# An early load of w_query, a gather ring of six slots, and another order of the row turns in a hybrid decoder step

## The edit

Part 3 of `w_query` gets a place of its own, that of the two buffers `w_hi`, which are ring slots too, and is loaded when the output projection is done. Parts 4 to 7 follow into the three buffers as heads 0, 1, 2 and 4 finish. The first 36 gathers use six ring slots; the two slots that hold part 3 join once head 3 is done. Of the six, three lie over `x2T` and wait until all rows are turned, where before five were free at once. TensorE turns the rows of tiles 1 and 2 ahead of the rest of query 0, ScalarE copies all of tile 1 before it takes the root for tile 0, and VectorE looks for the keys, pairs and experts of block 1 after dots 7, 8 and 9 of block 0, not after 2, 4 and 6.

```diff
-        ring_at = ([at_act + 3 * size([P, D])] + [at_w + s * size([P, D]) for s in (2, 3, 0, 1)]
-                   + [at_tok + s * size([P, D]) for s in range(3)])
+        ring_at = ([at_act + 3 * size([P, D])] + [at_w + s * size([P, D]) for s in (2, 3)]
+                   + [at_tok + s * size([P, D]) for s in range(3)] + [at_w + s * size([P, D]) for s in (0, 1)])
-        wq_at = (at_qk + size([P, D]), at_raw + two, at_raw)
-        wq = [sb_at(f"wq{h}", [P, KT, 2 * P], F32, wq_at[h % 3]) for h in range(PH)]
+        wq_at = (at_qk + size([P, D]), at_raw + two, at_raw, at_w, at_qk + size([P, D]), at_raw + two, at_raw,
+                 at_qk + size([P, D]))
+        wq = [sb_at(f"wq{h}", [P, KT, 2 * P], F32, wq_at[h]) for h in range(PH)]
-        slot_of = [n % RING for n in range(len(order_of))]
+        FEW = 6
+        slot_of = [n % FEW if n < 6 * FEW else (n - 6 * FEW) % RING for n in range(len(order_of))]
-            for h in range(3, PH):
-                sp.wait_ge(mm_done, B_QRY + 2 * (h - 3) + 2)
+            sp.wait_ge(mm_done, B_QRY)
+            load_query(3)
+            for h, older in ((4, 0), (5, 1), (6, 2), (7, 4)):
+                sp.wait_ge(mm_done, B_QRY + 2 * older + 2)
                 load_query(h)
-                    if slot_of[n] in (5, 6, 7):
+                    if slot_of[n] in (3, 4, 5):
                         pool.wait_ge(x2_turned, 12)
+                    if slot_of[n] >= FEW:
+                        pool.wait_ge(mm_done, B_QRY + 8)
-            rows_out(1, 0)
+            for j in range(4):
+                rows_out(1, j)
             act.wait_ge(ms_done, 2)
             a.activation(root[:, 0:1], mean_sq[:, 0:1], ACT.Sqrt).then_inc(rt_done, 1)
-            query_out(B_QRY)
             act.wait_ge(rs_done, 2)
             soft_exp(0, P, rstd[:, 0:1])
-            for j in range(1, 4):
-                rows_out(1, j)
-            query_out(B_QRY + 1)
             for j in range(4):
                 rows_out(2, j)
             act.wait_ge(x2_read, 12)
             act.sem_inc(ss_done, 1)
+            query_out(B_QRY)
+            query_out(B_QRY + 1)
-                        if s == 2:
+                        if s == 7:
                             keys_of(1)
-                        if s == 4:
+                        if s == 8:
                             pairs_of(1)
-                        if s == 6:
+                        if s == 9:
                             experts_of(1)
-                        if s == 12:
+                        if s == 13:
                             row_scale((1, 2), 2)
+            for t in (1, 2):
+                for j in range(4):
+                    turn_rows(t, j)
             rest_query(0)
-            turn_rows(1, 0)
             rest_query(1)
-            for j in range(1, 4):
-                turn_rows(1, j)
-            for j in range(4):
-                turn_rows(2, j)
```

## The computation

```python
def peer(h, w_query, sub_keys, expert_u, expert_v):      # h = rmsnorm(x2, norm2_g)
    q = (ht @ w_query).reshape(T, PEER_HEADS, 2, DQ_HALF)  # 8 heads, w_query 2048 x 2048 f32
    s1 = jnp.einsum('thd,nd->thn', q[:, :, 0], sub_keys[0])
    s2 = jnp.einsum('thd,nd->thn', q[:, :, 1], sub_keys[1])
    v1, i1 = lax.top_k(s1, 16); v2, i2 = lax.top_k(s2, 16)
    cand = (v1[..., :, None] + v2[..., None, :]).reshape(T, PEER_HEADS, 256)
    top, pos = lax.top_k(cand, 16)
    idx = ...                                   # rows of expert_u and expert_v, 2048 f32 each
    u = jnp.take(expert_u, ib, axis=0)
    w = gb * jax.nn.gelu(jnp.einsum('thkd,td->thk', u, xb), approximate=False)
    vg = jnp.take(expert_v, ib, axis=0)
    return jnp.einsum('thk,thkd->td', w, vg)
```

## Baseline

| what | before |
|---|---|
| median of 3 runs | 2310.61 us |
| profiled execution, its time and its span | 2312.01 us, 2310.3 us |
| mean granted TensorE clock | 0.87 |
| busy PE, DVE, ACT, POOL | 1790.9, 1603.8, 597.4, 937.3 us |
| chain that ended last | PE 51%, DMA 30%, POOL 8%, DVE 7%, issue 3% |
| `dot` on VectorE (L1489), mean of 256 | 2290 ns |
| matmuls of `weigh` on TensorE (L1909), mean of 1008, four per gather | 837 ns |

### One profiled run, no edit

One profiled execution on the slowest core, in us unless ns is written; L12 is line 12 of the kernel. 1 busy time (PEld: TensorE's weight loads), 2 busy tenths in 40 slices (PEclk: granted clock), 3 DMA queues, 4 the chain that ended last, 5 costly groups with the idle time before them and its releaser, 6 DMA issues.

```text
span 2310.3 us, 24016 instructions
## 1 busy us (share of the span) xinstructions
PE 1790.9 (78%) x9239; PEld 1275.8 (55%) x9239; DVE 1603.8 (69%) x2046; ACT 597.4 (26%) x897; POOL 937.3 (41%) x736
## 2 busy tenths in 40 slices
PE   8999999999999999958776665656545456756565
PEld 8999999999999999835443222222212122122222
DVE  5544556646555554497787888789788887688766
ACT  5333555545545544410110000001000010010001
POOL 2000110110111101257575656657676665566653
PEclk9999999999999999979897777777777777877778
DMA  9876877887878776699999999999999999999997
GB/s 249 212 191 200 231 228 244 246 246 211 255 211 253 218 226 203 236 418 423 423 427 427 427 427 427 427 427 402 427 428 427 427 427 427 428 418 426 427 427 328
DMA packets 433958, 781.58 MB, mean 338 GB/s; under 512 B 39104, under 2 KB 353368, under 8 KB 365736
## 3 DMA queue, kind: packets, MB, share of 16 engines
q0 software_dynamic: 89424, 597.80, 62.0%
q1 hardware_dynamic: 342800, 179.97, 27.7%
q10 hardware_dynamic: 1624, 2.31, 0.3%
HBM read 756.74 MB, written 23.35 MB: 338 GB/s over the span
## 4 chain that ended last, share of the span: by engine, by line
PE 51%; DMA 30%; POOL 8%; DVE 7%; issue 3%; ACT 0%; DVEq 0%; SPq 0%; POOLq 0%; ACTq 0%
DMA ring<-in_expert_v,idx_all 26%; PE bank L1732 12%; PE bank L1733 12%; PE bank L1734 12%; PE bank L1909 10%; POOL ring L709 8%; DVE ring L1489 2%; DMA ring<-in_expert_v,idx_s 2%; DVE x_tok L1508 1%; PE bank L1888 1%; DMA ring<-in_expert_u,idx_all 1%; PE bank L1844 1%; PE bank L1931 1%; PE bank L1825 1%; DMA ring<-in_expert_u,idx_s 1%
## 5 line engine op out<-in xcount | busy, mean ns | idle before, releaser
L1909 PE MATMUL bank<-ring,diag 128*128 128x512 f32 x1008 | 679.4, 837 | 473.9 <-DMA ring<-in_expert_v,idx_all 392.2
L1909 PEld LDWEIGHTS bank<-ring,diag 128*128 128x128 f32 x1008 | 263.1, 274 | 879.2 <-issue 790.1
L1489 DVE CUSTOM_DVE_ANT_0 ring<-ring,xn_tok 128x2048 f32<-128x2048 f32 x256 | 583.7, 2290 | 213.3 <-DMA ring<-in_expert_u,idx_all 207.9
L1732 PE MATMUL bank<-act_hi,w_hi 128*128 128x264 f32 x2272 | 654.4, 288 | 3.0 <-DVE w_lo L1089 3.0
L1733 PE MATMUL bank<-act_lo,w_hi 128*128 128x264 f32 x2272 | 645.2, 284 | 0.0
L1734 PE MATMUL bank<-act_hi,w_lo 128*128 128x264 f32 x2272 | 645.1, 284 | 0.0
L1089 DVE TENSOR_TENSOR w_lo<-raw,w_hi 128x2048 fp32r<-128x2048 f32 x142 | 325.6, 2293 | 318.9 <-ACT w_hi L742 318.2
L709 POOL DMA_INDIRECT ring<-in_expert_u,idx_all x256 | 425.0, 1660 | 271.2 <-DVE w_all L1489 86.9
L709 POOL DMA_INDIRECT ring<-in_expert_v,idx_all x256 | 380.7, 1487 | 278.0 <-PE bank L1909 210.9
L1732 PEld LDWEIGHTS bank<-act_hi,w_hi 128*128 128x128 f32 x2272 | 429.2, 189 | 22.2 <-issue 18.6
L1733 PEld LDWEIGHTS bank<-act_lo,w_hi 128*128 128x128 f32 x2272 | 429.4, 189 | 1.7 <-issue 1.7
(11 more groups left out here) (314 smaller groups left out, 1142.8 us busy)
## 6 DMA issues: line engine op xcount, KB each, us to landing
raw<-in_w_in SPq DMA_DIRECT2D x129, 1024.0 KB, 6.8
s_ring<-in_state_gla POOLq DMA_DIRECT2D x64, 256.0 KB, 5.8
out<-s_ring POOLq DMA_DIRECT2D x64, 256.0 KB, 5.8
raw<-in_w_out SPq DMA_DIRECT2D x16, 1024.0 KB, 5.9
wq<-in_w_query SPq DMA_DIRECT2D x8, 2048.0 KB, 24.7
v_row<-v_samples POOLq DMA_DIRECT2D x32, 256.0 KB, 6.0
ring<-in_expert_u,idx_all POOLq DMA_INDIRECT x256, 13.7
ring<-in_expert_v,idx_all POOLq DMA_INDIRECT x256, 13.7
```

Of the source, the lines that this page charges most:

```text
L1489: v.tensor_tensor_reduce(ring[k][:], ring[k][:], xn_tok[:, b // PH, :], 1.0, 0.0, ALU.mult, ALU.add, w_all[:, b * TOPK + s:b * TOPK + s + ...
L1732: mm(out, hi_, act_hi[:, k, :], start=(k == 0), stop=False)
L1909: ins = mm(bank[sum_bank(t) + j][:], diag[nth % N_DIAG][:], ring[k][:, j * 512:(j + 1) * 512], start=first, stop=stop)
```

## Measured

The kernel needs nearly the same time, 0.16% less.

The changed kernel took 2306.45 us, the median of 20 runs (2305.16 to 2312.3); in the same comparison the kernel before took 2310.72 us (2309.53 to 2311.63). The ratio is 0.9984, with a 95% interval of 0.9978 to 0.9990: faster by 4.3 us by the medians, and by 2.3 to 5.1 us by the interval.

What follows compares the result with a forecast made beforehand. The prediction took the kernel as bound by its DMA engines from the first gather on, at 427 GB/s. Its sum was 2310.6 - 4.9 (part 3 moved) + 0.7 (short gaps) = 2306.4 us, between 2304.9 and 2309.8 us.

Steps and rivals of the forecast that it cites:

- the early load: Part 3 of w_query, 2.10 MB, moves from behind the first gather to 940 to 957 us, where engines idle: 4.9 us gained.
- Six slots cost little: Six ring slots for the first 36 gathers should nearly do; 0.7 us lost to short gaps, above all where TensorE weighs.
- The key search was counted as worth nothing: Key search moved to dot 7 fills waits of 12.71 us (VectorE) and 12.51 us (GpSimd), hidden behind queued transfers: no gain.
- as long as the transfers never run dry: From the first gather on, an engine's wait costs nothing under this condition; no separate size given.
- The early row turns were counted on to free slots 3 to 5 in time: At the ring's start, earlier row turns should free slots 3 to 5 about when the third gather is issued.
- The landing time of a gather was to shrink with the ring: A gather's 13.7 us to landing are mostly time in the queue of eight, and shrink with six slots; no size given.
- six slots would have lost 13 us: If 13.7 us are latency, 36 gathers lose 0.37 us each, ending at about 2319 us; chance of slower 0.08.

## Afterwards

### Why the prediction was right in its time, and which step of it fell short

**The main cause.** The kernel became faster because 2.10 MB of `w_query` left the stretch in which the DMA engines never rest. Before and after alike they move 417 GB/s from 957 to 1202 us and 427 GB/s from 1200 to 1500 us; part 3 went to 940 to 950 us, where they had moved 72 GB/s and now move 261. With part 3 loaded among the gathers again and all else as changed, the kernel took 2312.28 us and not 2306.45. With one more part left out of the bound stretch it took 2301.6 us, 4.85 us less, where 2.10 MB at 427 GB/s are 4.9 us (its interval, 2298.0 to 2304.2 us, allows for some 3 us either way). The forecast priced the early load at 4.9 us, allowed 0.7 us for gaps, and came to 2306.4 us; measured were 2306.45 us. That the two agree to 0.05 us is luck, as the interval of the gain reaches from 2.3 to 5.1 us; the mechanism of the early load is what the runs bear out.

The Trainium skill (HBM Reference, Specifications (TRN2)) says that a core which streams alone reaches about 425 GB/s, limited by its 16 DMA engines and above its share of the memory. The traces of this case agree: 427 GB/s on one core, held from 1200 to 1500 us.

**Six slots cost little: right, with the late key search.** The forecast allowed 0.7 us for them. With the new order (rows turned early, key search after dot 7) and part 3 loaded late, the kernel with eight slots took 2311.72 us and the one with six 2312.28 us, 0.56 us, which is less than the measurements tell apart.

**The key search was counted as worth nothing: this step fell short.** The forecast said that VectorE's wait of 12.71 us hid behind queued transfers, so that a key search after dot 7 brought no gain. For a ring of eight slots that is right: the new order alone, on the kernel before, took 2311.72 us, no faster than before. For six slots it is not. With the key search put back after dot 2, part 3 early and six slots, the kernel took 2311.97 us, and the whole gain was lost: VectorE held the slots, GpSimd issued no gather for 17.44 us, and the DMA engines fell to 199 GB/s from 992 to 997 us. In the kernel before, 11 gathers were issued before that wait, eight slots and the three that the first dots had freed; here it was 9. Two gathers are 2.10 MB or 4.9 us of transfer, about what the kernel lost (5.5 us). An estimate of what was still queued when GpSimd issued again, from the gathers and the two parts of `w_query` issued since 957 us less the bytes moved: 11.5 + 4.2 - 12.95 = 2.8 MB in the kernel before, 6.5 us at 427 GB/s, and 9.4 + 4.2 - 13.06 = 0.6 MB with the key search after dot 2 and six slots, 1.3 us. The later key search pays no time back by itself, but it is the condition under which the early load may be paid with two slots. The forecast named the condition ("as long as the transfers never run dry") and examined it for the wait only in the kernel before. Its time held because the change brings both halves, and in that it was lucky: it did not count the late key search as a condition.

**The early row turns were counted on to free slots 3 to 5 in time: they did, but were not needed.** In the changed kernel the fourth gather, the first that waits for the turned rows, went out at 961.66 us after 1.07 us of waiting. With the rows turned late, and the rest as changed, the kernel took 2305.98 us. GpSimd then stood 7.93 us for the turned rows, but as the rest of query 0 came first, part 4 was issued 10.6 us earlier (958.30 and not 968.91 us) and filled the gap. With the key search after dot 2 as well, so with part 3 early, six slots and the whole old order, it took 2310.57 us.

**The landing time of a gather was to shrink with the ring: it did, by about 1 us.** Over the whole run the median from issue to landing was 13.7 us before and 14.9 us after, but only the first 36 gathers use six slots. With the new order and part 3 late, the gathers issued from 957 to 1050 us landed in 13.1 us (median) with eight slots and in 12.0 us with six, in one trace each. The forecast needed only that these times are queueing and not latency, by which six slots would have lost 13 us. That held: the rate did not fall, and in the kernel before a gather landed in as little as 5.7 us. The Trainium skill (DMA: Bandwidth & Descriptors, Queues, rings and completion order) says that each engine goes round the queues that have work, packet by packet. The landing times agree: a part of `w_query` lands in 8.0 us at the shortest, and in 41.5 us (median of the three parts issued from 957 to 1050 us) beside the gathers.

### What to carry to other kernels

Where the DMA engines bound a stretch, look for a transfer in it that can go to an idle one, and price it by its bytes over the rate that the trace shows. If the room for it comes out of a ring, add up what is still queued, in bytes over the rate, when the longest wait of a consumer begins, and what other queues issue meanwhile: that sum in microseconds must cover the wait with some to spare (here nothing was lost where 6.5 us were left over, and the engines fell to 199 GB/s where 1.3 us were). An idle wait that costs nothing today is paid for by buffer depth, and turns into lost time once that depth is spent elsewhere.

### What the runs showed of the hardware that was not expected

One issue of a gather on GpSimd takes longer while VectorE runs a wide instruction (128x2048, a dot above all). Two issues in the timeline of the kernel after, the first beside short instructions of VectorE, the second within a row of dots:
```profile
959.65 0.94 POOL L715 DMA_INDIRECT ring<-in_expert_u,idx_all  x1 [0.30 <-issue]
...
968.12 1.90 POOL L715 DMA_INDIRECT ring<-in_expert_u,idx_all  x1 [0.30 <-issue]
```
Of the 528 issues in that trace, the 144 with no wide instruction of VectorE beside them took 0.93 to 1.04 us. The 157 that lay within wide ones for at least four fifths of their time took 2.08 us (median), and up to 7.2 us. Why is not shown. The mean of all is 1.58 us, less than the 2.46 us that a gather takes to move at 427 GB/s, so on the average the issues keep up; that no single slow one cost time is not shown.
